# RG-LRU heads of a hybrid decoder layer taken in pairs, with the convolutions on four quarter tiles of TensorE

## The diff under test

The heads are taken in pairs. The x-branch channels of two heads are reordered on the host: the first slab of a pair holds the first 64 channels of both heads, the second slab the last 64 of both. A conv tap is then four matmuls with diagonal weights of 64 x 64: input half i by output half j. They write halves of two PSUM banks, one for each head, so that a bank holds one whole head again. Convs are done and emptied one third of the tokens at a time. P and M of a head now share one buffer set, and the two heads of a pair have one each. A pair's P gates, decays, roots and scans come as one batch of two heads, and its M ones as another. The G slabs of a pair follow the x slabs of the next pair. A pair's program begins at the jobs of PAIR_START and lasts 38 jobs, so the last one reaches into the output projection's jobs (part 5). LSQ_N moves the squares of the branch's output norm.

```diff
+        heads = []
+        for a in range(8):
+            heads += [(k, 4, 2 * a + j) for j in range(2) for k in "PM"]
+            if a:
+                heads += [("G", 4, 2 * a - 2), ("G", 4, 2 * a - 1)]
+        return z + heads + [("G", 4, 14), ("G", 4, 15)]
...
+PAIR_START = [HEAD0, HEAD0 + 18, HEAD0 + 34, HEAD0 + 50] + [HEAD0 + 66 + 18 * a for a in range(4)]
+PAIR_STEPS = 38
+def pair_steps(n):
+    return [(a, n - t) for a, t in enumerate(PAIR_START) if 0 <= n - t < PAIR_STEPS]
+CONV_P = {9: 0, 10: 1, 11: 2}
+CONV_M = {12: 0, 13: 1, 14: 2}
+U1_STEP = [34] * 4 + [36] * 4
+GATE_P = {15: (0, 0), 16: (0, 1), 17: (1, 0), 18: (1, 1)}
+GATE_M = {23: (0, 0), 24: (0, 1), 25: (1, 0), 26: (1, 1)}
...
-LSQ_N = {14 + 2 * h: h for h in range(16)}
+LSQ_N = {24 + h: h for h in range(16)}
...
+        dgh = [A.alloc([128, 4, 64], BF16) for _ in range(4)]
...
-        xlp = A.alloc([128, 3 * PW], BF16)
-        rap, iip, mp = (A.alloc([128, 3 * PW], F32) for _ in range(3))
-        xlm = A.alloc([128, NM], BF16)
-        ram, iim, mm = (A.alloc([128, NM], F32) for _ in range(3))
+        xlp, xlm = [A.alloc([128, NU], BF16)], [A.alloc([128, NU], BF16)]
+        rr, ii, mm = zip(*[[A.alloc([128, NM], F32) for _ in range(3)] for _ in range(2)])
...
+        def unit_before(kind, h):
+            return ("P", h) if kind == "M" else ("M", h - 2) if h >= 2 else None
...
+        def pe_conv_pair(e, w, kind, a, ti):
+            urs, nos = (urP, P_NO) if kind == "P" else (urM, M_NO)
+            c0, n = (PT if kind == "P" else TT)[ti]
+            if kind == "M":
+                c0, n = c0 + 1, min(n, SQ0 - c0)
+            banks = conv_banks(ti)
+            for j in range(2):
+                w.wait_ge(PO, "dg", 2 * a + j)
+                w.wait_ge(AC, "ev", kind, 4, 2 * a + j, 1)
+                if kind == "M" and ti == 2:
+                    w.wait_ge(PO, "ux", kind, 4, 2 * a + j)
+            for i in range(2):
+                ps.wait_free(w, banks[i])
+                ps.hold(banks[i], AC, "cvp", kind, 2 * a + i, ti)
+            for k in range(4):
+                for i in range(2):
+                    for j in range(2):
+                        u = urs[nos[kind, 4, 2 * a + j] % 2]
+                        m = e.matmul(ps_all[64 * j:64 * j + 64, banks[i], 0:n], lhsT=dgh[(2 * a + j) % 4][64 * i:64 * i + 64, k, :],
+                                     rhs=u[64 * i:64 * i + 64, c0 + k:c0 + k + n], start=k == 0, stop=k == 3)
+            if kind == "M" and ti == 2:
+                for k in range(4):
+                    for i in range(2):
+                        for j in range(2):
+                            u = urs[nos[kind, 4, 2 * a + j] % 2]
+                            m = e.matmul(by_seq(ps_all[64 * j:64 * j + 64, banks[i], n:n + 64]), lhsT=dgh[(2 * a + j) % 4][64 * i:64 * i + 64, k, :],
+                                         rhs=samples_of(u)[64 * i:64 * i + 64, :, k:k + 4], start=k == 0, stop=k == 3)
+            m.then_inc(*PE.ev("cvp", kind, a, ti))
+            if ti == 2:
+                for j in range(2):
+                    PE.at["cv", kind, 4, 2 * a + j] = PE.at["cvp", kind, a, 2]
+        def pe_pairs(e, w, n):
+            for a, d in pair_steps(n):
+                if d in CONV_P:
+                    pe_conv_pair(e, w, "P", a, CONV_P[d])
+                if d in CONV_M:
+                    pe_conv_pair(e, w, "M", a, CONV_M[d])
+                if d in GATE_P:
+                    pe_gate(e, w, "P", 2 * a + GATE_P[d][0], GATE_P[d][1])
+                if d in GATE_M:
+                    pe_gate(e, w, "M", 2 * a + GATE_M[d][0], GATE_M[d][1])
...
+        def act_conv_pair(e, w, kind, a, ti):
+            c0, n = (PT if kind == "P" else TT)[ti]
+            w.wait_ge(PE, "cvp", kind, a, ti)
+            for i in range(2):
+                h = 2 * a + i
+                if a and ti == 0:
+                    w.wait_ge(DV, "q", kind, h - 2)
+                dst = (xlp if kind == "P" else xlm)[i]
+                e.activation(out=dst[:, c0:c0 + n], in_=ps_all[:, conv_banks(ti)[i], 0:n], func=AF.Identity, bias=cols[:, C_CLB + h:C_CLB + h + 1], scale=1.0).then_inc(*AC.ev("cvp", kind, h, ti))
+                AC.at["cv", kind, 4, h] = AC.at["cvp", kind, h, ti]
+        def act_pairs(e, w, n):
+            for a, d in pair_steps(n):
+                if d in CONV_P:
+                    act_conv_pair(e, w, "P", a, CONV_P[d])
+                if d in CONV_M:
+                    act_conv_pair(e, w, "M", a, CONV_M[d])
+                if d in GATE_P:
+                    act_gate(e, w, "P", 2 * a + GATE_P[d][0], GATE_P[d][1])
+                if d in GATE_M:
+                    act_gate(e, w, "M", 2 * a + GATE_M[d][0], GATE_M[d][1])
+                if d == 18:
+                    act_decay(e, w, "P", 2 * a)
+                    act_decay(e, w, "P", 2 * a + 1)
+                if d == 20:
+                    act_root(e, w, "P", 2 * a)
+                    act_root(e, w, "P", 2 * a + 1)
+                if d == 26:
+                    act_decay(e, w, "M", 2 * a)
+                    act_decay(e, w, "M", 2 * a + 1)
+                if d == 28:
+                    act_root(e, w, "M", 2 * a)
+                    act_root(e, w, "M", 2 * a + 1)
...
+            dst = (rr, ii)[which][h % 2]
             bias = (hba, hbx)[which][:, h:h + 1]
             w.wait_ge(PE, "gate", kind, h, which)
-            if h:
-                w.wait_ge(DV, "scan" if which == 0 else "bt", kind, h - 1)
+            before = unit_before(kind, h)
+            if before:
+                w.wait_ge(DV, "scan" if which == 0 else "bt", *before)
...
+        def dve_pairs(e, w, n):
+            for a, d in pair_steps(n):
+                h0, h1 = 2 * a, 2 * a + 1
+                if d == 17:
+                    dve_q(e, w, "P", h0)
+                if d == 19:
+                    dve_q(e, w, "P", h1)
+                    dve_aa(e, w, "P", h0)
+                    dve_aa(e, w, "P", h1)
+                if d == 21:
+                    dve_bt(e, w, "P", h0)
+                    dve_scan(e, w, "P", h0)
+                if d == 22:
+                    dve_bt(e, w, "P", h1)
+                    dve_scan(e, w, "P", h1)
+                if d == 25:
+                    dve_q(e, w, "M", h0)
+                if d == 27:
+                    dve_q(e, w, "M", h1)
+                    dve_aa(e, w, "M", h0)
+                    dve_aa(e, w, "M", h1)
+                if d == 29:
+                    dve_bt(e, w, "M", h0)
+                    dve_scan(e, w, "M", h0)
+                if d == 30:
+                    dve_bt(e, w, "M", h1)
+                    dve_scan(e, w, "M", h1)
+                if d == 33:
+                    dve_u(e, w, h0)
+                if d == U1_STEP[a]:
+                    dve_u(e, w, h1)
...
+            for n in range(PAIR_START[7] + PAIR_STEPS - N5):
+                dve_pairs(e, w, N5 + n)
...
+        def pool_diag_head(e, w, s):
+            if s < 4:
+                w.wait_ge(PE, "cv", *CONVS[-1])
+                w.wait_ge(PE, "cv", *CONVS[-2])
+            else:
+                w.wait_ge(PE, "cv", "M", 4, s - 4)
+            for k in range(4):
+                col = C_CLW + 16 * k + s
+                i = e.tensor_scalar(out=dgh[s % 4][:, k, :], in0=ident2, scalar1=cols[:, col:col + 1], scalar2=None, op0=MUL)
+            i.then_inc(*PO.ev("dg", s))
...
+def _halves(v):
+    s = v.shape[:-1]
+    return np.ascontiguousarray(np.swapaxes(v.reshape(s + (8, 2, 2, 64)), -3, -2)).reshape(v.shape)
...
+    wi[:, 2048:4096] = _halves(wi[:, 2048:4096])
```

More of the change, by code:

```diff
@@ L46, in round_list @@
     if part == 4:
-        return z + [(k, 4, h) for h in range(16) for k in "PMG"]
+        heads = []
[4 more added lines that the diff above has]
+        return z + heads + [("G", 4, 14), ("G", 4, 15)]
     return [("O", 5, f) for f in range(16)]
@@ L54 @@
 HEAD0 = 12
+N5 = len(JOBS[4])
+PAIR_START = [HEAD0, HEAD0 + 18, HEAD0 + 34, HEAD0 + 50] + [HEAD0 + 66 + 18 * a for a in range(4)]
[7 more added lines that the diff above has]
+GATE_M = {23: (0, 0), 24: (0, 1), 25: (1, 0), 26: (1, 1)}
 def slab_key(key):
@@ L74 @@
         CONV_AFTER[ORDER[_i + 1]] = _key
-CONVS = [CONV_AFTER[k] for k in ORDER if k in CONV_AFTER] + [(k, 4, h) for h in range(16) for k in "PM"]
+CONVS = [CONV_AFTER[k] for k in ORDER if k in CONV_AFTER]
 CONV_NO = {k: i for i, k in enumerate(CONVS)}
@@ L309, in build @@
         ident_f = A.alloc([32, 32], F32)
+        ident2 = A.alloc([128, 64], BF16)
         ones_b = A.alloc([128, 128], BF16)
@@ L375, in const_dve @@
             e.memset(ps_all[:, 3:6, :], 0.0)
+            w.wait_ge(PO, "idb", 1)
+            e.tensor_copy(out=ident2[0:64], in_=ident_b[0:64, 0:64])
+            e.tensor_copy(out=ident2[64:128], in_=ident_b[64:128, 64:128])
             w.wait_ge(C_IN, "cols")
@@ L397, in build @@
         urM = A.alloc2([128, 1140], BF16)
+        DG = A.off
         dg = A.alloc2([128, 4, 128], BF16)
+        MISC2 = A.off
```

(83 more changed lines are left out.)

## The computation

```python
def rglru(xc, w_a, b_a, w_x, b_x, lam, h0, reset_first):
    Bn, L, _ = xc.shape
    xf = xc.astype(jnp.float32)
    xh = xf.reshape(Bn, L, LRU_HEADS, LRU_HEAD_DIM)            # 16 heads of 128 channels
    r = jax.nn.sigmoid(jnp.einsum('blhi,hij->blhj', xh, w_a.astype(jnp.float32)) + b_a.astype(jnp.float32)).reshape(Bn, L, D_LRU)
    i = jax.nn.sigmoid(jnp.einsum('blhi,hij->blhj', xh, w_x.astype(jnp.float32)) + b_x.astype(jnp.float32)).reshape(Bn, L, D_LRU)
    log_a = -LRU_C * r * jax.nn.softplus(-lam.astype(jnp.float32))
    a = jnp.exp(log_a)
    mult = jnp.sqrt(-jnp.expm1(2.0 * log_a))
    if reset_first:
        mult = mult.at[:, 0].set(1.0)
    bt = mult * i * xf
    bt = bt.at[:, 0].add(a[:, 0] * h0.astype(jnp.float32))
    _, h = lax.associative_scan(_lin_combine, (a, bt), axis=1)
    return h, h[:, -1]

# in mixer():
    proj = h @ w_in
    gate_lru, x_lru, z, xbc_raw, dt_raw = proj[..., :o1], proj[..., o1:o2], proj[..., o2:o3], proj[..., o3:o4], proj[..., o4:]
    xl, lru_buf_new = causal_conv(x_lru, conv_lru_w, conv_lru_b, lru_buf)      # 4 taps along the tokens
    hl, lru_h_new = rglru(xl, lru_wa, lru_ba, lru_wx, lru_bx, lru_lambda, lru_h0, reset_first)
    lru_out = rmsnorm(hl * jax.nn.gelu(gate_lru.astype(jnp.float32)), g_lru_out)
    # the Mamba-2 branch: conv, silu, chunks of 128 tokens, gate, group norm -> ssd_out
    mix = jnp.concatenate([lru_out.astype(h.dtype), ssd_out], axis=-1) @ w_out
```

## Where the time went without the edit

| what | value |
|---|---|
| time, median of 3 runs | 2576.61 us (2556.14 to 2582.64) |
| profiled execution, span of the slowest core | 2567.9 us (cores: 2551.2 to 2567.9 us) |
| TensorE (PE) busy | 2371.9 us, 92% of the span |
| VectorE (DVE) busy | 1111.4 us, 43% |
| ScalarE (ACT) busy | 902.8 us, 35% |
| GpSimd (POOL) busy | 366.5 us, 14% |
| TensorE's share of the chain that ended last | 77% |

### One profiled run, no edit

The page is one execution under the profiler, slowest core; times in us unless marked ns, Lnnn a source line. Parts: engine busy times, 40 slices in busy tenths (PEclk is TensorE's granted clock), DMA queues, the critical chain, the costliest instruction groups (busy, mean ns, idle before and its releaser), DMA issues.

```text
span 2567.9 us, 40417 instructions; the slowest of 8 cores (2551.2 to 2567.9 us)
## 1 busy us (share of the span) xinstructions
PE 2371.9 (92%) x16136; PEld 1500.0 (58%) x16176; DVE 1111.4 (43%) x1835; ACT 902.8 (35%) x1285; POOL 366.5 (14%) x638
## 2 busy tenths in 40 slices
PE   6989898899996888999889999999999999999994
PEld 3556565565664555565556566666666666666662
DVE  3512654636646656666651165223213312331255
ACT  4423553545647665555553322100110011001132
POOL 1021231122311112222210000000000000000000
PEclk9999999999998899999999999999999999999997
DMA  8213344333333257888436565444444444444433
GB/s 228 80 28 63 73 78 72 57 67 74 73 76 68 53 108 161 179 184 185 125 94 168 107 144 94 68 73 74 68 73 73 68 74 73 69 74 72 69 58 139
DMA packets 160872, 241.44 MB, mean 94 GB/s; under 512 B 33808, under 2 KB 108304, under 8 KB 160688
## 3 DMA queue, kind: packets, MB, share of 16 engines
q0 software_dynamic: 38448, 131.71, 31.6%
q1 hardware_dynamic: 121088, 102.69, 14.6%
q10 hardware_dynamic: 1152, 4.46, 0.4%
HBM read 333.47 MB, written 37.05 MB: 144 GB/s over the span
## 4 chain that ended last, share of the span: by engine, by line
PE 77%; DVE 7%; DMA 6%; ACT 5%; issue 3%; SPq 1%; DVEq 0%; ACTq 0%
PE ps L564 25%; PE ps L1739 18%; PE ps L1721 18%; PE ps L1708 5%; PE ps L584 4%; DMA arena<-ac_dram 4%; PE ps L541 2%; DVE arena L1352 1%; PE ps L598 1%; DMA arena<-xp 1%; DVE arena L1330 1%; ACT arena L1001 1%; DVE arena L1185 1%; DVE arena L1848 1%; ACT arena L1011 1%
## 5 line engine op out<-in xcount | busy, mean ns | idle before, releaser
L564 PE MATMUL ps<-arena 128*128 128x364 bf16 (+4 forms) x6048 | 988.3, 320 | 17.1 <-DVE arena L1097 6.6
L564 PEld LDWEIGHTS ps<-arena 128*128 128x128 bf16 (+1 forms) x6048 | 585.7, 99 | 352.5 <-issue 34.9
L1721 PE MATMUL ps<-arena 128*128 128x364 bf16 (+1 forms) x3072 | 475.6, 317 | 0.0
L1739 PE MATMUL ps<-arena 128*128 128x364 bf16 (+1 forms) x3072 | 475.1, 317 | 0.0
L1721 PEld LDWEIGHTS ps<-arena 128*128 128x128 bf16 x3072 | 299.9, 98 | 175.1 <-issue 0.6
L1739 PEld LDWEIGHTS ps<-arena 128*128 128x128 bf16 x3072 | 300.0, 98 | 174.5
L1770 ACT ACTIVATE arena<-ps 128x728 f32<-128x728 f32 (+1 forms) x128 | 72.8, 621 | 753.0 <-PE ps L1721 753.0
L1821 DVE TENSOR_TENSOR arena<-arena 128x1088 bf16<-128x1088 f32 x64 | 82.7, 1292 | 379.0 <-ACT arena L1770 379.0
L1443 POOL TENSOR_SCALAR arena<-arena 128x128 bf16<-128x128 bf16 x304 | 204.3, 686 | 84.5 <-PE ps L584 82.3
L1837 DVE TENSOR_TENSOR arena<-ps,arena 128x728 f32<-128x728 f32 (+1 forms) x128 | 86.7, 719 | 269.6 <-PE ps L1739 269.6
L584 PE MATMUL ps<-arena 128*128 128x364 bf16 (+3 forms) x912 | 146.2, 309 | 2.1 <-ACT arena L831 2.1
(11 more groups left out here) (204 smaller groups left out, 2062.1 us busy)
## 6 DMA issues: line engine op xcount, KB each, us to landing
arena<-w_in POOLq DMA_DIRECT2D x72, 512.0 KB, 6.5
arena<-w_up POOLq DMA_DIRECT2D x64, 512.0 KB, 5.3
arena<-w_down POOLq DMA_DIRECT2D x64, 512.0 KB, 5.2
arena<-ac_dram SPq DMA_DIRECT2D x32, 512.0 KB, 6.1
s_ssd<-arena SPq DMA_DIRECT2D x16, 1024.0 KB, 9.5
arena<-w_out POOLq DMA_DIRECT2D x32, 512.0 KB, 6.3
arena<-xm SPq DMA_DIRECT2D x12, 728.0 KB, 9.8
arena<-xr SPq DMA_DIRECT2D x16, 544.0 KB, 4.1
```

What stands on the lines that cost most here:

```text
L564: i = e.matmul(out, lhsT=wt[:, kc, :], rhs=xn[:, kc, c0:c0 + n], start=kc == 0, stop=kc == 15)
L1721: m = e.matmul(bks[:, ti, 0:nt], lhsT=sl[:, kc, :], rhs=hpT[:, kc, t0:t0 + nt], start=kc == 0, stop=kc == 15)
L1739: m = e.matmul(bks[:, ti, 0:nt], lhsT=sl[:, jc, :], rhs=hbuf[:, jc, t0:t0 + nt], start=jc == 0, stop=jc == 15)
```

## On the chip

Run time went down by 1.5%.

The kernel after takes 2536.14 us (median of four runs; 2522.62 us is the fastest), beside 2572.84 us for the kernel before with one more run. One of the four took 2822.51 us, with cores 0 to 3 at a granted clock of 0.86 and the others at 0.98, and such slow runs, which the kernel before has too, are left out of every ratio here. The ratio is 0.9846, with a 95% interval of 0.9807 to 0.9885: 1.5% faster, about 40 us. The profiled execution has a span of 2521.1 us, against 2567.9 us.

A forecast was written before the change was run, and what follows sets the result against it. TensorE was taken to set the pace where the heads run, about 750 to 1350 us. 30 + 40 + 10 - 15 = 65 us off 2576.6 gave 2512 us, 2474 to 2556 in 8 of 10 cases.

The forecast's parts named there:

- Convolutions: In the heads' convolutions on TensorE: quarter matmuls run side by side, so a pair costs what one head paid; 30 us saved.
- Waits won back: At the gate matmuls waiting for Tanh: second buffer set and thinner first pairs take back 40 of 65.6 us.
- thinner start: Beside the chunk work, where TensorE idles 24 of 100 us: first pairs start more thinly, within the 40 us of waits.
- Clock: On TensorE beside the chunk work, at a clock of 0.90: 10 us won by the clock.
- Given back: On VectorE: two heads' batches arrive together in front of the decode updates that free TensorE's banks; 15 us lost.

## Afterwards

### Why the prediction was right in direction and range, and where its sum was off

The 40 us have two causes of about equal size. One is the quarter tiles: with full tiles put back in the new order of work, and nothing else of the change undone, the heads' part took 17.7 of its 39.4 us more, since the convolutions then hold TensorE for 62.1 us and not for 35.9 us. The other is the new order with its second buffer set: it keeps the remaining 21.7 us, because the waits of the gate matmuls shrink by more than it adds in new waits. Both together bring TensorE's idle time in the heads' part from 79.7 to 66.0 us, and its convolutions from 60.4 to 35.9 us (mean of the cores). The direction and the range of the forecast held. Its sum was 25 us too high, mostly since new waits cost twice the 15 us that it had put down for them.

**Convolutions, forecast 30 us.** The forecast had row halves of the array running side by side, as column halves do, so that a pair costs what one head had cost. The step held, with the size a little high: 24.5 us less of TensorE. Four quarter matmuls do run side by side; 16 of them span 0.79 us, where 8 full ones span 1.35 us. The shortfall is the price of cutting each convolution into thirds: with full tiles the new order costs 62.1 us where the old one cost 60.4 us, and each of the 48 groups of quarter matmuls pays 0.09 us more before full-width work goes on. The quarters themselves save the difference to 35.9 us, 26.2 us. The Trainium skill, TensorEngine Tiling (Array Packing), Key Properties, states that different tiles can load weights and multiply in parallel; the trace agrees with it by these 0.79 us. Of the 26.2 us, 17.7 us reached the time: TensorE idles 5.5 us more (66.0 us, against 60.5 with full tiles) when its own work is shorter, and about 3.3 us go into the change from full-width matmuls to quarter ones.

**Waits won back, forecast 40 us.** The forecast had the second buffer set, and a thinner start beside the chunk work, take back 40 of the 65.6 us for which the gate matmuls wait for Tanh. That wait fell to 19.9 us, by 45.7 us. That the amount came out near is in part luck, for the reason held only where a scan was in the way. It was right for the stretch with the decode updates: there Tanh stood behind the scan of the head before on one buffer. The kernel before with nothing but a second decay buffer for the M pass had 2.1 us of idle TensorE there in place of 20.0 us, and took 33.0 us less in the heads. Beside the chunks the reason is mostly another. Of the 34.5 us that the gates wait there, 27.7 us, in three waits, come because ScalarE works in order and stands at the chunks' Exp, which waits for VectorE; 6.4 us more are a wait for the scan. In the kernel before, ScalarE's timeline ahead of the longest such wait but one reads (start, duration, line, then idle time and its end):

```profile
869.12 1.04 ACT L927 ACTIVATE arena<-arena 128x1024 bf16<-128x1024 f32 x1
875.47 1.06 ACT L929 ACTIVATE arena<-arena 128x1024 bf16<-128x1024 f32 x1 [5.31 <-DVE arena L1187]
876.54 1.28 ACT L1001 ACT_TABLE_LOAD   x1
877.84 1.17 ACT L1001 ACTIVATE arena<-ps,arena 128x1092 f32<-128x1092 f32 x1
```

The Tanh (L1001) that TensorE had waited for 9.96 us comes behind an Exp (L929) for which ScalarE was idle 5.31 us. The second buffer hardly helps there: in the old order it left 29.0 us of these waits. What helped is not shown by an experiment; the likely reason is that less of the heads' work stands in that stretch, which took 175.4 us, from 191.2.

**Clock, forecast 10 us: it gave nothing where it was forecast.** The granted clock, a mean over the two levels of 1.2 and 2.4 GHz, is 0.90 of full speed in the window from 750 to 850 us before and after. Over the whole stretch beside the chunks it rose from 0.88 to 0.93 (mean of the cores), but the projection jobs there, each from its first start to its last end, took 115.9 us in all, from 114.7. TensorE is still idle there for 34.5 us, from 42.4. Over all stretches these jobs took 541.2 us, from 543.8: 2.6 us less, most of it in the decode stretch (203.9 us, from 207.3).

**Given back, forecast 15 us: this is the term that was mis-sized, and its place was wrong.** The prediction had the two heads' batches delay the decode updates on VectorE. That cost 3.8 us more than before (7.1 against 3.3 us on the slowest cores; 7.1 against 1.4 us in the mean of all). The larger part is on ScalarE: the convolution matmuls wait 28.6 us, where they had waited 2.1 us. A pair's convolution works on thirds, two banks each out of three, so the third one cannot start before the second is half emptied, and ScalarE may be in a batch of the older pair then. This is its timeline under the longest of these waits, 8.45 us of TensorE until 862.06 us (L952 empties a third):

```profile
853.62 1.04 ACT L1021 ACTIVATE arena<-arena 128x1024 bf16<-128x1024 f32 x1
857.00 1.06 ACT L1023 ACTIVATE arena<-arena 128x1024 bf16<-128x1024 f32 x1 [2.33 <-DVE arena L1262]
858.07 1.28 ACT L1106 ACT_TABLE_LOAD   x1
859.37 2.11 ACT L1106 ACTIVATE arena<-arena 128x1088 f32<-128x1088 f32 x2
861.38 0.97 ACT L952 ACTIVATE arena<-ps,arena 128x347 bf16<-128x347 f32 x2
```

Ahead of the emptying stand the two Exp of the chunks, the second of which waits 2.33 us for VectorE, and then the batch: a table load of 1.28 us and two roots, 2.11 us. So the batch is 3.4 of the 8.45 us. With the emptying put ahead of the batches, the waits for it fell from 19.5 to 12.3 us, the longest from 8.5 to 5.0 us, and the heads took 3.3 us less, which is not far clear of the scatter between cores. So the batches are a part of these waits, and the chunks' Exp ahead of the emptying is the other. With the decode updates put ahead of the batches on VectorE, the decode matmuls' wait went and the heads took 4.9 us less. The Trainium skill, TensorEngine Tiling (Array Packing), PSUM Bottleneck, states that tiling speeds up TensorE but not the emptying of PSUM. The trace agrees: emptying the heads' convolutions took ScalarE 32 passes of 1.15 us before, about 37 us, and takes 96 passes of 0.55 us after, about 53 us, since a third is emptied at a time, while TensorE's waits for free banks ahead of the convolutions grew by 26.5 us.

The terms as measured are 24 (convolutions) plus 46 (gates) plus 3 (clock) minus 30 (26.5 and 3.8 of new waits) minus 3 (change to quarter matmuls), so 40 us, where the forecast had 30 plus 40 plus 10 minus 15, 65 us. The waits in it are those of one core of each kernel; in the mean of the cores, idle time of every kind fell by 13.7 us, so a rest of 2 us is in no term.

**What the change needed and what it did not.** In the decode stretch the new order without the quarter tiles won 5.3 us (297.0 to 291.7), and had 16.8 us of idle TensorE, from 20.0. The old order with one more buffer won 21.9 us there. So in that stretch the order in pairs brought back nearly as many waits as it took away, and over the whole heads' part it won 21.7 us by itself, less than the 33.0 us of the one buffer. What it has ahead of the buffer alone is that it lets the quarter tiles in. Whether quarter tiles on an order without these batches would add their 17.7 us to the 33.0 us was not tried: the quarters need the slabs of both heads first. What share of the 15.8 us beside the chunks comes from the thinner start alone was not isolated either; with full tiles the new order took 10.7 us off there.

### What to carry to other kernels

When an engine waits for another through a buffer that is in use, try the one further buffer alone before a new order of the work: here it gave 33 us in the stretches it acts on, where the whole change gave 39 us (by whole times 0.8%, against 1.5%). Work put together in batches on an in-order engine holds up the short pieces that empty a bank for someone else, so those pieces are worth a try ahead of the batch (7 us less of waits here, and about 3 us of time), and their waits belong into the sum of a prediction, engine by engine. Where whole times scatter by more than the effect, compare the time between the same two pieces of work on all cores.

### What the hardware showed that was not expected

- The overlap of quarter tiles does not depend on listing them in turn. With all 8 matmuls of one input half listed ahead of the 8 of the other, a third spans 0.81 us in place of 0.79 us, where two quarters at a time would need about twice that. The Trainium skill, TensorE: Matmul & The Clock Gate, Part 3 on packing small matmuls, states that matmuls keep strict order in start and end. This run differs from it for quarters in different rows of the array, as far as the rounds show (the records do not name the quarter): four start within 30 ns, and 16 need four rounds.
- A group of quarter matmuls between full-width work costs more than its rounds, at both ends. From the start of the last full-width matmul of 364 elements to the first quarter one pass 0.246 us, where 0.153 us pass with full tiles; from the start of the last quarter matmul of 364 elements to the next full-width one again 0.246 us, where 0.154 us pass. That is 0.09 us at each change. At the near end it came to 3.3 us, for the 34 of 48 groups ahead of which TensorE is not idle.
- Each change of ScalarE's function set took 1.28 us in both traces, the figure of the Trainium skill, ScalarE: Activation LUTs, What ACT_TABLE_LOAD costs. The same section adds a drain of about 1.38 us to each switch; here the first pass started 0.02 us after the load (858.07 and 1.28, then 859.37).
